# A decoder layer on one core: branch merge and output product in one stage, and their weights split in the first stage

## Chip, cores and metric

One core of a Trainium2 chip runs the whole program. The metric is the device time of one execution in microseconds (us), median of three runs.

## What is computed

The reference is one decoder layer over 2048 tokens of width 1024, in float32. Cut to the parts that the text needs:

```python
h = layer_norm(x, ln_in_g, ln_in_b)
proj = h @ w_in                                    # 1024 x 5120: 16 column tiles for mixers, 24 for gates
y_a, y_b, y_c = conv(...), stick_breaking_attention(...), spatial_gating(...)   # (2048, 256) each
gates = sigmoid(gate_logits.reshape(b, s, 3, d) + b_gate)
merged = sum(gates[:, :, i] * (branches[i] @ w_br[i]) for i in range(3))
mix = merged @ w_o                                 # 1024 x 1024
h = layer_norm(DEEPNORM_ALPHA * h + mix, ln_mix_g, ln_mix_b)
ffn = moe_ffn(h, w_router, router_bias, w_gate, w_up, w_down)    # 16 experts in 4 groups, top-2 in one group
h = layer_norm(DEEPNORM_ALPHA * h + ffn, ln_ffn_g, ln_ffn_b)
```

## The kernel before

Every large product keeps float32 accuracy by a split: an operand is a high part, rounded to the type float32r, plus a low part, the rest. A product is three matmuls: high x high, high x low, low x high. ScalarE (ACT) makes high parts with a copy, VectorE (DVE) or GpSimd (POOL) makes low parts with a subtraction. All engines run their instructions in order and wait on semaphores. Each stage is a function with one block, at whose end all engines meet.

1. `norm_and_project` (L141): the first layer norm, transposition of h, and the 16 column tiles of the projection that are no gates. The first two tiles run with the norm; then a loop over j = 1 to 7 does two tiles (b = 0, 1) each, and for each tile four units (t = 0 to 3, `TT`) of 512 tokens. A unit is `product_unit` (L63): 8 x 3 = 24 matmuls of 512 columns, into accumulator t of four. ACT evacuates it (L287), SP stores it.
2. In the same loop the expert weights are split ahead of time and kept in DRAM (`ex_split`), a chunk of 128 x 1024 at a time (`Presplit`, L109 to L138). POOL issues the load of `ps_raw` (L122); ACT waits for it and for the last store, and makes the high part (L129); POOL subtracts (L135), issues the store of `ps_pair` (L137), and then the next load. `ps_raw` and `ps_pair` exist once. ACT does `high_chunk` (L312) behind the evacuations of t = 1 and t = 3: four chunks in one pass of the loop, 28 in all.
3. `gates_and_local_mixers` (L402): half of the gate tiles, two of the mixers, and 12 more chunks (8 of them queries and keys). `attention_and_gates` (L745): attention and the other gate tiles.
4. `merge_branches`: loads and splits w_br, and goes over 4 blocks of 512 tokens (t) and 8 column tiles (m). A step is 18 matmuls of 512 columns (L1282 to L1284) into one of two accumulator sets; DVE multiplies three results by the gates (L1257) and adds (L1263); SP stores the merged row in DRAM and loads the next gates (ring of 4). The branch outputs y are split into double buffers.
5. `mix_out`: splits w_o, and goes over 16 tiles of 128 tokens: loads the merged rows, splits them, 48 matmuls of 512 columns (L1502 to L1504), residual, statistics (L1480), power for the reciprocal root on POOL (L1404), `normalise` (L1488), scale and shift on POOL (L1409, L1411), transposition (L1527) and the router product (L1516).
6. `dispatch` and `experts`: routing and the grouped experts.

Of the kernel before, what the change touches and what calls it, by code (L numbers as in the profile page):

```python
# [14 lines left out]
P = 128  # L15
D = 1024
# [17 lines left out]
N_CHUNKS = EG * GUC  # L34
LOCAL_GATES = 12
QK_CHUNKS = 8
FIRST_QK = 2 * (GATES - 2) + 1
# [103 lines left out]
def norm_and_project(nc, sem, x, ln_g, ln_b, h_dram, w_tiles, w_raw, w_hi, w_lo, w_loaded, w_high, w_split,  # L141
# [8 lines left out]
    with ExitStack() as ctx:  # L150
# [48 lines left out]
        with nc.Block() as block:  # L199
# [49 lines left out]
            def _(pool):  # L249
# [881 lines left out]
def merge_branches(nc, sem, projT, yT, w_br, w_raw, w_loaded, mergedT, w_o, w_o_raw, w_o_loaded):  # L1131
# [5 lines left out]
    WP = 4  # L1137
    rows_of = lambda i: slice(i * KB, (i + 1) * KB)
    part_of = lambda i: slice(i * (D // WP), (i + 1) * (D // WP))
    sem.phase()  # L1140
    with ExitStack() as ctx:
        sb = lambda n, s, dt=F32: ctx.enter_context(nc.sbuf_tensor(n, s, dt))
        w_hi = sb("mb_w_hi", [P, B * KB, D], F32R)
        w_lo = sb("mb_w_lo", [P, B * KB, D], F32R)
        y_raw = sb("mb_y_raw", [P, B * KB, NT])
        y_hi = sb("mb_y_hi", [P, 2, B * KB, NT], F32R)
        y_lo = sb("mb_y_lo", [P, 2, B * KB, NT], F32R)
        gate = sb("mb_gate", [P, 4, B, NT])
        part = sb("mb_part", [P, 2, B, NT])
        acc = ctx.enter_context(nc.psum_tensor("mb_acc", [P, 2, B, NT], F32))  # L1150
        y_loaded = [sem(f"mb_y_loaded{i}") for i in range(B)]
        gate_loaded = [sem(f"mb_gate_loaded{b}") for b in range(4)]
        w_hi_done = sem("mb_w_hi_done")
        w_lo_done = sem("mb_w_lo_done")
        y_hi_done = sem("mb_y_hi_done")
        y_lo_done = sem("mb_y_lo_done")
        product_done = sem("mb_product_done")
        gated = sem("mb_gated")
        summed = sem("mb_summed")
        stored = [sem(f"mb_stored{b}") for b in range(2)]  # L1160
        gates_dram = projT[GATES:COLS].rearrange("(i m) p s -> m p i s", i=B)
        n_items = TT * KT

        with nc.Block() as block:

            @block.sync
            def _(sp):
                def load_y(t):
                    for i in range(B):
                        sp.dma_start(y_raw[:, rows_of(i)], yT[:, rows_of(i), bass.ds(t * NT, NT)]  # L1170
                                     ).then_inc(y_loaded[i], 16)

                def load_gates(t, m):
                    sp.dma_start(gate[:, m % 4], gates_dram[m, :, :, bass.ds(t * NT, NT)]
                                 ).then_inc(gate_loaded[m % 4], 16)

                sp.dma_start(w_raw[:], w_br).then_inc(w_loaded, 16)
                load_y(0)
                for m in range(4):
                    load_gates(0, m)  # L1180
                for b in range(2):
                    sp.sem_inc(stored[b], 16)
                with sp.Fori(0, TT // 2) as j:
                    for b in range(2):
                        t = 2 * j + b
                        for m in range(KT):
                            n = t * KT + m
                            if m == 0:

                                sp.wait_ge(y_lo_done, B * (t + 1))  # L1190
                                load_y((t + 1) % TT)
                            sp.wait_ge(summed, 2 * n + 2)
                            sp.dma_start(mergedT[m, :, bass.ds(t * NT, NT)], part[:, m % 2, 0]
                                         ).then_inc(stored[m % 2], 16)
                            if m % 4 == 3:
                                row = bass.ds(KT // TT * t + m // 4, 1)
                                sp.dma_start(w_o_raw[:, row], w_o[:, row]).then_inc(w_o_loaded, 16)

                            ahead = t if m < KT - 4 else (t + 1) % TT
                            load_gates(ahead, (m + 4) % KT)  # L1200
                for b in range(2):
                    sp.wait_ge(stored[b], 16 * (n_items // 2) + 16)
                for b in range(4):
                    sp.wait_ge(gate_loaded[b], 16 * (n_items // 4 + 1))
                for i in range(B):
                    sp.wait_ge(y_loaded[i], 16 * (TT + 1))
                sp.wait_ge(w_o_loaded, 16 * KT)
                sem.clear_last_phase(sp)

            @block.scalar  # L1210
            def _(act):
                def y_high(t, b):
                    for i in range(B):
                        act.wait_ge(y_loaded[i], 16 * (t + 1))
                        nc.scalar.copy(y_hi[:, b, rows_of(i)], y_raw[:, rows_of(i)]).then_inc(y_hi_done, 1)

                act.wait_ge(w_loaded, 16)
                for i in range(WP):
                    nc.scalar.copy(w_hi[:, :, part_of(i)], w_raw[:, :, part_of(i)]).then_inc(w_hi_done, 1)
                    if i == 0:  # L1220
                        y_high(0, 0)
                with act.Fori(0, TT // 2) as j:
                    for b in range(2):
                        t = 2 * j + b
                        act.wait_ge(product_done, t * KT + 1)
                        y_high(t + 1, 1 - b)

            @block.vector
            def _(dve):
                def y_low(t, b):  # L1230
                    for i in range(B):
                        r = rows_of(i)
                        dve.wait_ge(y_hi_done, B * t + i + 1)
                        nc.vector.tensor_tensor(y_lo[:, b, r], y_raw[:, r], f32(y_hi[:, b, r]), ALU.subtract  # L1234
                                                ).then_inc(y_lo_done, 1)

                dve.sem_inc(gated, 2 * B)
                for i in range(WP):
                    r = part_of(i)
                    if i == 1:  # L1240
                        y_low(0, 0)
                    dve.wait_ge(w_hi_done, i + 1)
                    nc.vector.tensor_tensor(w_lo[:, :, r], w_raw[:, :, r], f32(w_hi[:, :, r]), ALU.subtract
                                            ).then_inc(w_lo_done, 1)
                with dve.Fori(0, TT // 2) as j:
# [879 lines left out]
```

## Time and profile before

| | us |
|---|---|
| median of 3 runs (2093.56 to 2094.74) | 2094.12 |
| the profiled execution | 2092.35 |
| its span | 2090.8 |
| TensorE busy | 1862.8 (89%) |
| VectorE busy | 823.4 (39%) |
| ScalarE busy | 502.5 (24%) |
| GpSimd busy | 572.2 (27%) |

The span goes from the first to the last instruction. Busy shares are averages over stages with different limits, so the stages are looked at one by one. A matmul's own length (0.39 us for 512 columns) is longer than the distance from start to start of matmuls in a row, since they are pipelined; work is counted by that distance. In a line of time "[1.82 <-DMA ps_raw<-gu_w_in]" means that the engine was idle for 1.82 us before this instruction, and that a DMA into `ps_raw` ended it. PEclk is the granted clock of TensorE as a share of 2.4 GHz.

### The profile page before, as it was taken

Reading aid. Unit: us, or ns where it says so; the run is one execution under the profiler, and the core shown is the slowest. Engines: PE = TensorE matmul, PEld = TensorE weight load, DVE = VectorE, ACT = ScalarE, POOL = GpSimd, SP = SyncE. Lnnn points to the kernel's source line nnn. Section 1 sums busy time; section 2 is a strip of 40 time slices with the busy share of each in tenths; the row PEclk is TensorE's granted clock in tenths of the full one; section 3 lists DMA queues with packets and bytes.
Section 4 is the critical chain, followed back from the end, with each engine's and each line's share of the span. In section 5 each row is a group of like instructions: output and inputs, shape, how many; then the busy total and the mean of one; then the engine's idle time right before and its main releaser. Section 6 shows DMA issues by size and latency. Waiting matters only on the chain. (4 is left out here: it accounts for less than half of the span.)

```text
span 2090.8 us, 25189 instructions
## 1 busy us (share of the span) xinstructions
PE 1862.8 (89%) x8520; PEld 1484.5 (71%) x8521; DVE 823.4 (39%) x1230; ACT 502.5 (24%) x754; POOL 572.2 (27%) x529
## 2 busy tenths in 40 slices
PE   3799999969999999999999958858999449999996
PEld 3588888858778778878787846647888436766673
DVE  6710101012323246656666647655333302333232
ACT  1222222232333234444444420002111001101110
POOL 5612333322232211111111000003444322433443
PEclk9899999989999999999999979979999669999998
DMA  6546666656465542223121078884333561524410
GB/s 228 194 152 221 219 210 216 217 190 231 165 232 196 183 142 66 87 78 97 61 85 58 28 241 255 265 247 142 121 119 102 194 262 40 202 90 172 171 48 31
DMA packets 137372, 327.07 MB, mean 156 GB/s; under 512 B 17744, under 2 KB 42960, under 8 KB 127440
## 3 DMA queue, kind: packets, MB, share of 16 engines
q1 hardware_dynamic: 118880, 242.11, 34.4%
q0 software_dynamic: 18416, 83.96, 11.9%
q8 instruction: 46, 0.75, 0.2%
q14 instruction: 30, 0.25, 0.0%
HBM read 196.91 MB, written 130.69 MB: 157 GB/s over the span
## 5 line engine op out<-in xcount | busy, mean ns | idle before, releaser
L60 DVE TENSOR_TENSOR w_lo<-w_raw,w_hi 128x1024 fp32r<-128x1024 f32 x40 | 66.4, 1660 | 432.3 <-ACT w_hi L54 393.5
L68 PE MATMUL np_acc<-hT_hi,w_hi 128*128 128x512 f32 (+1 forms) x512 | 203.3, 397 | 4.4 <-DVE hT_lo L327 3.4
L1086 DVE TENSOR_TENSOR_SCAN at_s<-at_s 128x512 f32<-128x512 f32 (+3 forms) x160 | 175.1, 1095 | 70.7 <-POOL at_s L897 40.8
L69 PE MATMUL np_acc<-hT_lo,w_hi 128*128 128x512 f32 (+1 forms) x512 | 201.9, 394 | 0.0
L70 PE MATMUL np_acc<-hT_hi,w_lo 128*128 128x512 f32 (+1 forms) x512 | 201.8, 394 | 0.0
L68 PE MATMUL gm_acc<-hT_hi,w_hi 128*128 128x512 f32 x384 | 154.2, 402 | 15.9 <-ACTq L610 15.9
L68 PE MATMUL at_acc<-hT_hi,w_hi 128*128 128x512 f32 x384 | 152.2, 396 | 5.8 <-PEq L488 5.8
L70 PE MATMUL at_acc<-hT_hi,w_lo 128*128 128x512 f32 x384 | 151.7, 395 | 0.0
L69 PE MATMUL at_acc<-hT_lo,w_hi 128*128 128x512 f32 x384 | 151.5, 395 | 0.0
L69 PE MATMUL gm_acc<-hT_lo,w_hi 128*128 128x512 f32 x384 | 150.9, 393 | 0.0
L70 PE MATMUL gm_acc<-hT_hi,w_lo 128*128 128x512 f32 x384 | 150.7, 392 | 0.0
L1969 PE MATMUL ex_y<-dn_raw,ex_hT_sb 128*128 x304 | 133.7, 593 | 1.2 <-DVE ex_o L1992 1.2
L1934 PE MATMUL ex_gu<-gu_w,ex_xT_hi 128*128 x304 | 128.0, 421 | 5.1 <-DVE ex_xT_lo L1982 5.1
L135 POOL TENSOR_TENSOR ps_pair<-ps_raw,ps_pair 128x1024 fp32r<-128x1024 f32 x28 | 66.9, 2389 | 210.2 <-ACT ps_pair L129 210.2
L1502 PE MATMUL mo_out<-mo_w_hi,mo_m_hi 128*128 128x512 f32 x256 | 103.2, 403 | 22.9 <-DVE mo_m_lo L1462 22.9
L1090 DVE TENSOR_TENSOR at_b_lo<-at_t_ps,at_b_hi 128x512 fp32r<-128x512 f32 (+3 forms) x160 | 93.3, 603 | 72.1 <-ACT at_b_hi L939 71.9
L1936 PE MATMUL ex_gu<-gu_w,ex_xT_hi 128*128 x304 | 120.0, 395 | 0.0
L1935 PE MATMUL ex_gu<-gu_w,ex_xT_lo 128*128 x304 | 119.9, 394 | 0.0
L1282 PE MATMUL mb_acc<-mb_y_hi,mb_w_hi 128*128 128x512 f32 x192 | 80.6, 420 | 42.6 <-DVE mb_y_lo L1234 22.9
L68 PEld LDWEIGHTS np_acc<-hT_hi,w_hi 128*128 128x128 f32 x512 | 97.6, 191 | 25.9 <-issue 4.2
L939 ACT CAST at_b_hi<-at_t_ps 128x512 fp32r<-128x512 f32 (+3 forms) x160 | 79.8, 526 | 147.8 <-PE at_y_ps L1034 128.8
L70 PEld LDWEIGHTS np_acc<-hT_hi,w_lo 128*128 128x128 f32 x512 | 97.7, 191 | 20.6
(205 smaller groups left out, 3586.7 us busy)
## 6 DMA issues: line engine op xcount, KB each, us to landing
ex_split_scratch<-ps_pair POOLq DMA_DIRECT2D x32, 1024.0 KB, 5.4
gu_w<-ex_split_scratch SPq DMA_DIRECT2D x32, 1024.0 KB, 9.3
mb_gate<-projT_scratch SPq DMA_DIRECT2D x36, 768.0 KB, 8.0
w_raw<-w_in_in SPq DMA_DIRECT2D x40, 512.0 KB, 4.6
ps_raw<-gu_w_in POOLq DMA_DIRECT2D x32, 512.0 KB, 6.1
projT_scratch<-np_out SPq DMA_DIRECT2D x64, 256.0 KB, 2.5
projT_scratch<-gm_out SPq DMA_DIRECT2D x48, 256.0 KB, 2.7
projT_scratch<-at_out SPq DMA_DIRECT2D x48, 256.0 KB, 2.4
```

What stands on the lines that cost most here:

```text
L68: nc.tensor.matmul(out, w_hi[:, b, w], hT_hi[:, k, x], start=k == 0, stop=False)
L69: nc.tensor.matmul(out, w_hi[:, b, w], hT_lo[:, k, x], start=False, stop=False)
L70: last = nc.tensor.matmul(out, w_lo[:, b, w], hT_hi[:, k, x], start=False, stop=k == KT - 1)
L939: nc.scalar.copy(b_hi[:, u % RB, left(u):NT], t_ps[:, u % TB, left(u):NT]).then_inc(high_done, 1)
L1086: nc.vector.tensor_tensor_scan(x, x, x, start, ALU.mult, ALU.min).then_inc(scanned, 1)
L1090: nc.vector.tensor_tensor(b_lo[:, u % RB, left(u):NT], t_ps[:, u % TB, left(u):NT], f32(b_hi[:, u % RB, left(u):NT]), ALU.subtract).then_i ...
L1282: nc.tensor.matmul(out, w_hi[:, ik, c], y_hi[:, b, ik], start=k == 0, stop=False)
L1502: nc.tensor.matmul(o, m_hi[:, b, k], w_hi[:, k, x], start=k == 0, stop=False)
L1934: nc.tensor.matmul(gu_ps[:, c], xT_hi[:, i], w(0, cols), start=i == 0, stop=False)
L1935: nc.tensor.matmul(gu_ps[:, c], xT_lo[:, i], w(0, cols), start=False, stop=False)
L1936: last = nc.tensor.matmul(gu_ps[:, c], xT_hi[:, i], w(1, cols), start=False, stop=i == GUC - 1)
L1969: last = nc.tensor.matmul(y[:, c], hT_sb[:, e], w.rearrange("p o n -> p (o n)"), start=e == 0, stop=e == EG - 1)
```

## The change

`merge_branches` and `mix_out` become one stage, `merge_and_mix`, over 8 blocks of 256 tokens. The merged rows stay in SBUF: DVE multiplies by the gates and adds two, POOL adds the third, ACT makes the high part, POOL the low part. TensorE interleaves the merge steps of block t with the output product of the two tiles of block t-1. The accumulators of the output product are one set of two banks. w_br and w_o aren't loaded raw and split here; they are 14 more chunks of the split in the first stage, which does 6 chunks for each pair of column tiles instead of 4, and are loaded split (twice the bytes).

```diff
-FIRST_QK = 2 * (GATES - 2) + 1
+PER_PAIR = 6
+FIRST_QK = PER_PAIR * (GATES // 2 - 1) + 1
...
                 with pool.Fori(EARLY // 2, GATES // 2) as j:
-                    for i in range(4):
-                        n = 4 * (j - EARLY // 2) + i
+                    for i in range(PER_PAIR):
+                        n = PER_PAIR * (j - EARLY // 2) + i
                         low_chunk(pool, ps, n, n + 1)
...
                             evacuate(t, TT * m + t + 1, uses(m, t))
-                            if t % 2 == 1:
-                                high_chunk(act, ps, 4 * (j - EARLY // 2) + 2 * b + t // 2)
+                            if t < PER_PAIR // 2:
+                                high_chunk(act, ps, PER_PAIR * (j - EARLY // 2) + PER_PAIR // 2 * b + t)
```

The queues of the new stage (B = 3 branches, BT = 256, NB = 8 blocks, GR = HR = 4). SP:

```diff
+                def load_y(t):
+                    if t > 0:
+                        sp.wait_ge(merge_done, KT * t)
+                    for i in range(B):
+                        sp.dma_start(f32(y_lo[:, rows_of(i)]), yT[:, rows_of(i), t * BT:(t + 1) * BT]
+                                     ).then_inc(y_loaded[i], 16)
+                def load_gate(n):
...
+                    if n >= GR:
+                        sp.wait_ge(m_split, n - GR + 1)
...
+                load_y(0)
+                load_w_br(0)
+                for n in range(GR):
+                    load_gate(n)
+                for x in range(1, D // PART):
+                    load_w_br(x)
+                for k in range(KT):
+                    sp.dma_start(f32(w_o[:, k]), split_w[W_O_CHUNK + k]).then_inc(w_o_loaded, 16)
...
+                for t in range(NB + 1):
+                    a = 2 * (t - 1)
+                    for m in range(KT):
+                        if t < NB:
+                            load_gate(KT * t + m + GR)
+                        if m == 1:
+                            store_h2(a - 2)
+                        if m == 2 and t < NB:
+                            load_h(2 * t)
+                        if m == 5:
+                            store_h2(a - 1)
+                    if t + 1 < NB:
+                        load_y(t + 1)
+                    if t < NB:
+                        load_h(2 * t + 1)
```

POOL, ACT, DVE and TensorE:

```diff
+                    for m in range(KT):                      # POOL
+                        n = KT * t + m
+                        if t < NB:
+                            add_third(n)
+                            if m > 0:
+                                merged_low(n - 1)
...
+                        if m == 1 and t >= 2:
+                            affine(a - 1)
+                        if m == 4 and t >= 1:
+                            rstd(a)
+                        if m == 5 and t >= 1:
+                            affine(a)
+                    if t < NB:
+                        merged_low(KT * t + KT - 1)
...
+                    for m in range(KT):                      # ACT
+                        if t < NB:
+                            merged_high(KT * t + m)
+                        if m == 3:
+                            copy_turned(a - 1, 0)
+                            copy_turned(a - 1, 1)
+                    if t + 1 < NB:
+                        y_highs(t + 1)
+                    copy_turned(a, 0)
+                    copy_turned(a, 1)
...
+                    for m in range(KT):                      # DVE
+                        if t < NB:
+                            gate_products(KT * t + m)
+                        if m == 0 and t >= 2:
+                            normalise(a - 1)
+                        if m == 1 and t >= 1:
+                            add_residual(a, 0)
+                        if m == 3 and t >= 1:
+                            add_residual(a, 1)
+                            statistics(a)
+                        if m == 4 and t >= 1:
+                            normalise(a)
+                    if t + 1 < NB:
+                        y_low(t + 1)
+                    if t >= 1:
+                        add_residual(a + 1, 0)
+                        add_residual(a + 1, 1)
+                        statistics(a + 1)
...
+                    step(0)                                  # TensorE
+                    route(a - 2)
+                    step(1)
+                    mix(a, 0)
+                    step(2)
+                    step(3)
+                    turn(a - 1, 0)
+                    mix(a, 1)
+                    turn(a - 1, 1)
+                    step(4)
+                    route(a - 1)
+                    for m in range(5, KT):
+                        step(m)
+                    mix(a + 1, 0)
+                    turn(a, 0)
+                    mix(a + 1, 1)
+                    turn(a, 1)
```

`step` is a merge step: 18 matmuls of 256 columns, with a wait for the gate products of two steps before. `mix` is 24 matmuls of 512 columns, half the width of a tile's output product. `turn` is four transposes; it waits for ACT's `copy_turned` of the turn before. `route` is the router product of a tile. `affine` is the scale and the shift of a whole tile.

## Rows read from the trace of the kernel before

**Rows 1.** Windows: us, busy us (x instructions) of PE, PEld, DVE, ACT, POOL; PEclk, DMA share, GB/s.

```profile
255.00:299.00 44.00, 44.00 (x196) 36.41 (x194) 5.68 (x3) 11.27 (x15) 14.48 (x13) 1.00 0.64 215
423.70:439.50 15.80, 0.00 (x0) 0.00 (x0) 0.00 (x0) 1.57 (x2) 3.60 (x6) 0.63 0.42 151
...
1231.00:1394.60 163.60, 143.79 (x576) 114.54 (x576) 117.74 (x171) 17.73 (x16) 0.00 (x0) 0.92 0.88 265
...
1417.40:1629.40 212.00, 212.00 (x1082) 179.66 (x1083) 85.11 (x126) 31.11 (x31) 90.58 (x45) 0.99 0.35 113
1629.40:1647.60 18.20, 13.97 (x72) 12.82 (x70) 3.04 (x6) 3.47 (x6) 5.27 (x4) 0.59 0.15 59
```

**Rows 2.** Timeline of SP's queue (start us, us, what), first issues of merge and dispatch.

```profile
1216.40 0.34 SPq L1177 DMA_DIRECT2D w_br_raw<-w_br_in  x1
...
1647.58 0.35 SPq L1607 DMA_DIRECT2D dp_bias<-router_bias_in  x1
```

**Rows 3.** Timeline of ACT in the first stage, loop start, middle and end.

```profile
124.44 0.59 ACT L287 COPY np_out<-np_acc 128x512 f32<-128x512 f32 x1 [5.17 <-PE np_acc L70]
129.88 0.59 ACT L287 COPY np_out<-np_acc 128x512 f32<-128x512 f32 x1 [4.85 <-PE np_acc L70]
130.36 1.05 ACT L129 CAST ps_pair<-ps_raw 128x1024 fp32r<-128x1024 f32 x1
...
142.39 1.05 ACT L129 CAST ps_pair<-ps_raw 128x1024 fp32r<-128x1024 f32 x1 [1.05 <-DMA ps_raw<-gu_w_in]
...
273.87 1.05 ACT L129 CAST ps_pair<-ps_raw 128x1024 fp32r<-128x1024 f32 x1 [1.96 <-DMA ps_raw<-gu_w_in]
...
284.58 1.05 ACT L129 CAST ps_pair<-ps_raw 128x1024 fp32r<-128x1024 f32 x1 [1.79 <-DMA ps_raw<-gu_w_in]
...
426.28 1.04 ACT L129 CAST ps_pair<-ps_raw 128x1024 fp32r<-128x1024 f32 x1 [2.06 <-DMA ps_raw<-gu_w_in]
```

**Rows 4.** Timeline of POOL in the first stage, one chunk.

```profile
267.74 0.54 POOL L122 DMA_DIRECT2D ps_raw<-gu_w_in  x1 [0.16 <-issue]
275.00 2.40 POOL L135 TENSOR_TENSOR ps_pair<-ps_raw,ps_pair 128x1024 fp32r<-128x1024 f32 x1 [6.72 <-ACT ps_pair L129]
...
278.69 0.56 POOL L122 DMA_DIRECT2D ps_raw<-gu_w_in  x1
```

**Rows 5.** Timeline of PE, second stage, first and thirteenth matmul after the idle gap.

```profile
439.53 0.77 PE L68 MATMUL gm_acc<-hT_hi,w_hi 128*128 128x512 f32 x1 [15.93 <-ACTq L610]
...
444.79 0.44 PE L68 MATMUL gm_acc<-hT_hi,w_hi 128*128 128x512 f32 x1
```

**Rows 6.** Timeline of PE in the attention stage, around two matmuls of 256 columns.

```profile
763.01 0.28 PE L1034 MATMUL at_y_ps<-at_b_hi,at_dv 128*128 128x256 f32 x1
...
763.25 0.39 PE L68 MATMUL at_acc<-hT_hi,w_hi 128*128 128x512 f32 x1
```

**Rows 7.** Groups by line and shape: out<-in xcount, busy us, mean ns, idle before.

```profile
L1502 PEld LDWEIGHTS mo_out<-mo_w_hi,mo_m_hi 128*128 128x128 f32 x256 | 48.6, 190 | 32.6 <-DVE mo_m_lo L1462 23.3
...
L705 DVE TENSOR_TENSOR gm_fb<-gm_fT,gm_bias 128x256 f32<-128x256 f32 x16 | 6.7, 418 | 33.1 <-PE gm_fT L651 33.1
...
L1411 POOL TENSOR_TENSOR mo_h<-mo_h,mo_b 128x1024 f32<-128x1024 f32 x16 | 48.7, 3044 | 1.3
L1876 POOL TENSOR_TENSOR ex_o<-ex_o,ex_g 128x1024 f32<-128x1024 f32 x19 | 45.4, 2388 | 19.0 <-DVE ex_o L2005 19.0
...
L577 POOL TENSOR_TENSOR gm_vn<-gm_vn,gm_b 128x256 f32<-128x256 f32 x16 | 12.6, 784 | 1.3
```

**Rows 8.** Timeline of DVE in the output product, one tile's residual and normalise.

```profile
1506.64 0.69 DVE L1475 SCALAR_TENSOR_TENSOR mo_x<-mo_h,mo_out 128x512 f32<-128x512 f32 x1 [5.49 <-PE mo_out L1504]
...
1509.73 0.81 DVE L1488 TENSOR_SCALAR mo_x<-mo_x,mo_mv 128x1024 f32<-128x1024 f32 x1 [0.67 <-POOL mo_mv L1404]
```

**Rows 9.** Windows as in rows 1: large pieces alone, then pieces of 2 KB.

```profile
1220.00:1225.00 5.00, 0.00 (x0) 0.00 (x0) 0.00 (x0) 0.00 (x0) 0.00 (x0) 0.50 1.04 447
...
1231.00:1240.00 9.00, 9.00 (x28) 7.17 (x29) 8.73 (x8) 5.17 (x4) 0.00 (x0) 0.68 0.97 285
```

More of the change, by code:

```diff
@@ L1201, in _ @@
[L1201 to L1226, printed above, removed]
@@ L1440, in _, with y_highs, merged_high @@
-                steps(act, step)
+                def y_highs(t):
+                    if t > 0:
+                        act.wait_ge(merge_done, KT * t)
+                    for i in range(B):
+                        act.wait_ge(y_loaded[i], 16 * (t + 1))
+                        nc.scalar.copy(y_hi[:, rows_of(i)], f32(y_lo[:, rows_of(i)])).then_inc(y_high, 1)
+                def merged_high(n):
+                    t, m = divmod(n, KT)
+                    act.wait_ge(summed, n + 1)
+                    if t >= 2:
+                        act.wait_ge(mix_done, 4 * (t - 1))
+                    nc.scalar.copy(m_hi[:, t % 2, m], gate[:, n % GR, 0]).then_inc(m_high, 1)
@@ new lines, in copy_turned @@
+                def copy_turned(x, part):
+                    if x < 0:
+                        return
+                    act.wait_ge(turned, 2 * x + part + 1)
+                    if x > 0:
+                        act.wait_ge(logit_done, x)
+                    nc.scalar.copy(h2T[:, 4 * part:4 * part + 4], tp[:]).then_inc(h2T_done, 1)
+                y_highs(0)
+                for t in range(NB + 1):
+                    a = 2 * (t - 1)
+                    for m in range(KT):
[8 more added lines that the diff above has]
+                    copy_turned(a, 1)
@@ L1530, in _, with merge_step @@
-                steps(pe, step)
+                def merge_step(n):
+                    t, m = divmod(n, KT)
+                    if t == 0 and m % 2 == 0:
+                        pe.wait_ge(w_br_loaded[m // 2], 32)
+                    if n >= 2:
+                        pe.wait_ge(gated, B * (n - 1))
+                    c = slice(m * P, (m + 1) * P)
+                    for i in range(B):
+                        if m == 0:
+                            pe.wait_ge(y_split, B * t + i + 1)
+                        o = acc[:, n % 2, i]
+                        for k in range(KB):
+                            x = i * KB + k
+                            nc.tensor.matmul(o, w_br[:, x, 0, c], y_hi[:, x], start=k == 0, stop=False)
+                            nc.tensor.matmul(o, w_br[:, x, 0, c], y_lo[:, x], start=False, stop=False)
+                            last = nc.tensor.matmul(o, w_br[:, x, 1, c], y_hi[:, x], start=False, stop=k == KB - 1)
+                    last.then_inc(merge_done, 1)
@@ new lines, in turn @@
+                def turn(x, part):
+                    if x < 0:
+                        return
+                    pe.wait_ge(h2_done, x + 1)
+                    if 2 * x + part > 0:
+                        pe.wait_ge(h2T_done, 2 * x + part)
+                    for k in range(4):
+                        cols = slice((4 * part + k) * P, (4 * part + k + 1) * P)
+                        last = nc.tensor.transpose(tp[:, k], h[:, x % HR, cols], ident[:])
+                    last.then_inc(turned, 1)
```

503 lines of the change are left out of this document (192 added, 311 removed).

## The prediction

> **What bounds the kernel now.** I read the windows by stage first [rows 1]. TensorE is busy all of the time inside the projection loop (44.0 of 44.0 us) and in the output product (212.0 of 212.0), and 143.8 of 163.6 us in the merge. Between stages it stands still: 15.8 us behind the first one, and 22.8 between merge (ends 1394.6) and output product (starts 1417.4). The change is aimed at this last gap. From the first issue on SP's queue in the merge to that in dispatch lie 1647.58 - 1216.40 = 431.2 us [rows 2], the time that the new stage has to beat.
>
> Then I look at a part that seems to cost nothing, the weight chunks split in the background of the first stage. On ACT's line of time each `high_chunk` in the middle of the loop has a wait in front that a DMA ends ("<-DMA ps_raw") [rows 3]: ACT is there before the data. The chain of a chunk [rows 3, 4]: load issued 267.74, cast 273.87 (6.1 us for issue and transfer), POOL's subtraction 275.00, and store and next load issued by 278.69. Since `ps_raw` and `ps_pair` are single, no two chunks overlap: 10.9 us each. TensorE's beat for two units is the distance of two evacuations, 2 x 5.44 = 10.9 us (124.44 to 129.88 for one unit of 24 matmuls, 0.227 us each) [rows 3]. Two periods of different origin are equal here, and TensorE's busy share of 100% hides the second. From the first cast (130.36) to the last (426.28) are 27 steps, 10.96 us each [rows 3].
>
> **Part 1: 14 more chunks in the first stage.** For each pair of column tiles the chain goes from 4 to 6 chunks, 6 x 10.96 = 65.8 us against TensorE's 8 x 5.44 = 43.5. `high_chunk` stands in ACT's in-order queue between the evacuations; queued behind it are the next evacuations and `high_w`, and TensorE waits for them: it can run at most four accumulators ahead, and then goes at the chain's rate. The loop gets 42 chunks. The first cast moves from behind the evacuation of t=1 to behind that of t=0, to 124.9; the last comes 41 x 10.96 = 449.4 later, at 574.3 instead of 426.3: **+148 us**. What follows the last cast (subtraction, DMAs, the 15.8 us to the next stage) stays. Bounds: with the shortest step, 10.7 (273.87 to 284.58), +137; with the first one, 12.0 (130.36 to 142.39), +191, which one step alone shows. TensorE's low clock would not bind: a unit that starts cold does 12 starts in 5.3 us [rows 5] and the other 12 at 0.227, 8 us in all, and ACT frees an accumulator about every 10.9. The second stage keeps its 12 chunks: nothing.
>
> **Part 2: merge and output product in one stage.** *Matmuls.* The merge issues 1152 with 256 columns for 576 with 512. Pairs of 256 columns stand in the attention stage, 0.24 us for two starts [rows 6]; I take 0.119: 137.1 us for 130.8, +6. Bounds: no gain is possible with the columns the same; if in a long series the weight load shows, 0.190 [rows 7], +82. I stay with 0.119, the same shape. In the output product 212.0 - 768 x 0.227 = 37.7 us go to the transposes and router products of 14 tiles, 2.7 each [rows 1]. So a block of 256 tokens is 144 x 0.119 + 96 x 0.227 + 2 x 2.7 = 17.1 + 21.8 + 5.4 = 44.4 us of TensorE, eight of them 355.
>
> *A new wait: the reload of y.* `y_lo` and `y_hi` are single. `load_y(t+1)` stands on SP behind the `load_gate` of the last step, and that waits until POOL has split all eight merged rows. I walk a block from its step 0. The fourth product group, `mix_half(a, 1)`, ends at 21.7 us. Residual, statistics and power take 3.1 until `normalise` can start [rows 8]; in between stand a gate product with its sum, four DVE operations of 0.4, and two of POOL, 0.8 each [rows 7]: 28.4. Then `normalise` and the next gate product, 30.9; POOL: two small ones, 32.4, `affine` with 2 x 2.39 [rows 7], 37.2, and five or six small ones: 41.4. The y loads come behind 1.2 MB of gates, of which the first is issued at 39.2: 2.0 MB at 0.30 MB/us (265 GB/s at a share of 0.88 in the merge [rows 1]) and some 2 us of latency, 47.5 to 48. ACT's last cast of y, and behind it in ACT's queue `copy_turned(a, 0)`: 49.3. TensorE has done step 7 at 32.5 and has two mix halves and a turn of 11.4 us left: free at 43.9. It waits 5.4 us in `turn(a, 1)`, and step 0 of the next block is queued behind. In the merge it lost 163.6 - 19.8 idle - 130.8 = 13 us to a mean clock of 0.92 [rows 1] beside such waits; I add 2.5 for a block. Six blocks of 52.3 and one without reload of 44.4: 358.
>
> *Start.* SP issues all weights, 14.7 MB, ahead of `load_gate(4)`; with y, rows and six gates it is 18.9 MB. 9.4 MB of it have rows of 4 KB, at 447 GB/s [rows 9] 21 us; 9.5 MB have pieces of 1 KB, for which I take the 0.30 of 2 KB pieces, 32 us: landed at 54. TensorE does steps 0 to 5 while the columns arrive and then stands; steps 6 and 7 cold, the chain through DVE, POOL, ACT, POOL, and the reload of y with nothing to hide it come to 23: block 1 starts at **77**. Bounds: 67 (all at 447) to 92 (1 KB pieces at two thirds of that rate).
>
> The Trainium skill ("DMA: Bandwidth & Descriptors", Specifications) puts line rate at transfers of 512 B and more. By that all would move at 447 and block 1 would start 10 us earlier. The rows speak against it: pieces of 2 KB moved at 285 GB/s with the DMA engines at 0.97, the large ones at 447 with 1.04 [rows 9].
>
> *End.* Behind block 7: four mix halves 21.8, two tiles' turns and routers 5.4, a wait of 1; then from the last product to dispatch 18.2 as now [rows 1]: 46.4. Sum: 77 + 358 + 46 = 481 against 431: **+50 us**. What is removed (the trip of the merged rows through DRAM, both splits, one stage's start) lies in the 431 that go.
>
> POOL's add beside DVE's subtraction of two SBUF operands took 3.04 us, elsewhere 2.39 [rows 7]. The skill ("SBUF — State Buffer", SBUF: two separate sides) has GpSimd and such a DVE operation lock each other out for a whole instruction. Taken so for both halves of `affine`, 1.3 us a block come to the wait for y, 8 us in all. DVE's operations beside it are mostly gate products with one operand in PSUM, so the sum goes without.
>
> **Sum.** Span 2090.8 + 148 + 50 = 2289. The profiled run took 2092.35, 1.6 more than its span, and the median of the runs is 1.8 above that: **2292 us**.
>
> **Rivals.**
> A. *The merged stage runs at TensorE's rate*: weights in by 40 us, y in time. For it: the 355 us; against it: the order of SP's and ACT's queues. 60 + 7 x 44.4 + 46 = 417, that is 14 less than now: 2228. Chance 0.14.
> B. *Matmuls of 256 columns show their weight load in series*: 1152 x 0.071 = 82, less what it covers of the waits (up to 32): 2342 to 2374. 0.06.
> C. *The chain speeds up, since SP's transfers thin out* (the other side). With a step of 7.3 us, TensorE's own beat for six chunks, the first stage costs nothing, and with A the kernel is faster: 2090.8 - 14 + 3.4 = 2080. It decides from there. Against it: in a step 4.8 us are engine time and issue, and the DMA share is only 0.64 [rows 1], so there is little to be relieved. 0.03.
> D. *A part of it*: a step of 9 us gives 124.9 + 369 = 494, +68: 2212. 0.04.
> E. *TensorE is cold for whole pairs in the first stage*: 8 x 24 x 0.43 = 82 us a pair against 65.8, seven times: 2406. It needs every unit cold; runs of 10.9 us in a pair speak against it. 0.03.
>
> The forecast has 0.70. Range: from A to inside of B, **2225 to 2350**. Within 0.2% (about what a measurement of this kernel can tell from no change) 0.01, faster 0.03, slower 0.96.
>
> **What would show it.** Chunk subtractions (L135 now) still 10.7 to 11.1 us apart, 42 of them, and ACT's waits for `ps_raw` longer; TensorE busy about two thirds of that loop, its granted clock below 1. In the merged stage: starts of 256 columns 0.12 apart; TensorE idle for 20 us or more in the first block until gates land; then some 5 us in each block, ended by ACT's copy of turned rows or by y. It is wrong if the chunk step is under 10 us, if blocks take 45 us, or if the stage is shorter than 431.

## Result, and the profile of the changed kernel

| | before | after |
|---|---|---|
| median of 4 runs | 2094.43 us (2093.56 to 2095.84) | 2303.84 us (2299.68 to 2305.24) |
| ratio after / before | | 1.0996, 95% interval 1.0977 to 1.1015 |
| span of the profiled run | 2090.8 | 2303.7 |
| first cast of a chunk to start of the second stage | 130.4 to 439.5 | 124.3 to 584.4 |
| second stage and attention | 776.9 | 780.0 |
| merged stage, first issue to dispatch | 431.2 | 495.9 |
| dispatch to the end | 443.2 | 443.4 |

The forecast was 2292 us in a range of 2225 to 2350. Of the 212.9 us by which the span grew, 144.8 lie in the first stage, 64.7 in the merged one and 3.1 between them.

Page of the changed kernel, busy time, then the slices of TensorE and its clock:

```profile
PE 1920.8 (83%) x9096; PEld 1550.0 (67%) x9097; DVE 783.7 (34%) x1307; ACT 507.2 (22%) x828; POOL 704.9 (31%) x699
...
PE   4798777873899998999999962888888917999996
...
PEclk9999888886899999999999986899998958999998
```

TensorE's row has two valleys, slices 4 to 10 (the first stage) and 24 to 32 (the merged one). Its busy time grew by only 58 us (1862.8 before), the time by 213: most of the growth is idleness. Windows of both stages, columns as in [rows 1]:

```profile
124.00:570.00 446.00, 341.16 (x1320) 270.45 (x1318) 27.05 (x13) 81.80 (x110) 142.79 (x123) 0.88 0.55 192
1364.40:1388.00 23.60, 10.20 (x64) 10.00 (x65) 5.72 (x14) 2.66 (x5) 3.12 (x5) 0.65 1.00 312
1388.00:1420.00 32.00, 5.75 (x47) 5.40 (x45) 2.07 (x7) 0.81 (x2) 2.86 (x4) 0.66 1.02 402
...
1445.00:1800.00 355.00, 311.03 (x1905) 283.21 (x1905) 155.14 (x329) 45.78 (x96) 145.88 (x145) 0.91 0.39 109
```

In the loop of the first stage, where it was busy in all of a window [rows 1], TensorE is now busy 341 of 446 us. On ACT's line of time the casts of chunks answer to [rows 3]; they now have 9 us of waiting in front where there were 1 to 2:

```profile
124.30 1.05 ACT L133 CAST ps_pair<-ps_raw 128x1024 fp32r<-128x1024 f32 x1
135.92 1.05 ACT L133 CAST ps_pair<-ps_raw 128x1024 fp32r<-128x1024 f32 x1 [6.08 <-DMA ps_raw<-split_w_in]
146.53 1.05 ACT L133 CAST ps_pair<-ps_raw 128x1024 fp32r<-128x1024 f32 x1 [9.08 <-DMA ps_raw<-split_w_in]
...
569.99 1.04 ACT L133 CAST ps_pair<-ps_raw 128x1024 fp32r<-128x1024 f32 x1 [8.89 <-DMA ps_raw<-split_w_in]
```

From the first to the last of these casts are 41 steps of 10.87 us. The groups of the page say the same: ACT waits 360 us for raw chunks (first and second stage together), and TensorE waits 81 us for ACT's evacuation of an accumulator into `np_out`.

```profile
L72 PE MATMUL np_acc<-hT_hi,w_hi 128*128 128x512 f32 (+1 forms) x512 | 220.4, 430 | 84.5 <-ACT np_out L291 81.1
...
L133 ACT CAST ps_pair<-ps_raw 128x1024 fp32r<-128x1024 f32 x54 | 56.4, 1045 | 360.3 <-DMA ps_raw<-split_w_in 360.3
```

TensorE's line of time, first the start of the second stage ([rows 5] before), then blocks 0 and 1 of the merged stage, then the end of block 2:

```profile
584.37 0.77 PE L72 MATMUL gm_acc<-hT_hi,w_hi 128*128 128x512 f32 x1 [39.08 <-ACTq L614]
...
1375.64 0.58 PE L1453 MATMUL mm_acc<-mm_y_hi,mm_w_br 128*128 128x256 f32 x1 [19.62 <-DMA mm_w_br<-ex_split_scratch]
...
1421.18 0.55 PE L1453 MATMUL mm_acc<-mm_y_hi,mm_w_br 128*128 128x256 f32 x1 [27.43 <-DVE mm_gate L1384]
...
1440.92 0.55 PE L1453 MATMUL mm_acc<-mm_y_hi,mm_w_br 128*128 128x256 f32 x1 [13.41 <-DVE mm_y_lo L1377]
...
1546.22 1.09 PE L1481 MATMUL mm_tp<-ident,mm_h 128*128 128x128 f32 x4 [7.53 <-ACT mm_h2T L1350]
```

The merged stage begins with SP's first issue at 1364.39 and ends with dispatch's first at 1860.30. Block 0 waits for w_br, then 27 us for the gates behind all the weights, then for y; block 1 starts at 1440.92. Blocks 1 to 6 each hold a wait of 6.7 to 7.5 us near their end, named as ACT's copy. What the copy stood behind shows on the lines of POOL, SP's queue and ACT, the same block:

```profile
1533.41 1.44 POOL L1289 TENSOR_TENSOR mm_m_lo<-mm_gate,mm_m_hi 128x256 fp32r<-128x256 f32 x2
...
1533.21 0.48 SPq L1238 DMA_DIRECT2D h_scratch<-mm_h  x1
1534.18 1.15 SPq L1224 DMA_DIRECT2D mm_gate<-projT_scratch  x2
1535.38 2.31 SPq L1215 DMA_DIRECT2D mm_y_lo<-yT_scratch  x3
...
1543.67 1.92 ACT L1335 CAST mm_y_hi<-mm_y_lo 128x512 fp32r<-128x512 f32 x3 [9.78 <-DMA mm_y_lo<-yT_scratch]
1545.50 0.58 ACT L1350 COPY mm_h2T<-mm_tp 128x512 f32<-128x512 f32 x1
```

### The profile page after: what moved, and what is told of

It reads as the page before. It is cut to its first block and busy times, and to the rows that moved or that the text cites. A ratio compares the mean times of both kernels' runs of the same rounds, so it can differ in the third digit from the quotient of the medians.

```text
span 2303.7 us, 26173 instructions
## 1 busy us (share of the span) xinstructions
PE 1920.8 (83%) x9096; PEld 1550.0 (67%) x9097; DVE 783.7 (34%) x1307; ACT 507.2 (22%) x828; POOL 704.9 (31%) x699
## 5 line engine op out<-in xcount | busy, mean ns | idle before, releaser
L72 PE MATMUL np_acc<-hT_hi,w_hi 128*128 128x512 f32 (+1 forms) x512 | 220.4, 430 | 84.5 <-ACT np_out L291 81.1
L73 PE MATMUL np_acc<-hT_lo,w_hi 128*128 128x512 f32 (+1 forms) x512 | 214.4, 419 | 0.0
L74 PE MATMUL np_acc<-hT_hi,w_lo 128*128 128x512 f32 (+1 forms) x512 | 213.3, 417 | 0.0
L139 POOL TENSOR_TENSOR ps_pair<-ps_raw,ps_pair 128x1024 fp32r<-128x1024 f32 x42 | 99.7, 2374 | 296.1 <-ACT ps_pair L133 296.1
L72 PE MATMUL gm_acc<-hT_hi,w_hi 128*128 128x512 f32 x384 | 155.0, 404 | 39.1 <-ACTq L614 39.1
L72 PEld LDWEIGHTS np_acc<-hT_hi,w_hi 128*128 128x128 f32 x512 | 105.8, 207 | 119.1 <-ACT np_out L291 92.5
L1453 PE MATMUL mm_acc<-mm_y_hi,mm_w_br 128*128 128x256 f32 x384 | 119.9, 312 | 64.0 <-DVE mm_gate L1384 28.8
L72 PE MATMUL at_acc<-hT_hi,w_hi 128*128 128x512 f32 x384 | 152.2, 396 | 5.8 <-PEq L492 5.8
L133 ACT CAST ps_pair<-ps_raw 128x1024 fp32r<-128x1024 f32 x54 | 56.4, 1045 | 360.3 <-DMA ps_raw<-split_w_in 360.3
L1453 PEld LDWEIGHTS mm_acc<-mm_y_hi,mm_w_br 128*128 128x128 f32 x384 | 82.2, 214 | 65.6 <-issue 41.2
L74 PEld LDWEIGHTS np_acc<-hT_hi,w_lo 128*128 128x128 f32 x512 | 105.1, 205 | 24.0
L73 PEld LDWEIGHTS np_acc<-hT_lo,w_hi 128*128 128x128 f32 x512 | 106.0, 207 | 21.9
```

The costliest lines, as they stand in the source:

```text
L72: nc.tensor.matmul(out, w_hi[:, b, w], hT_hi[:, k, x], start=k == 0, stop=False)
L73: nc.tensor.matmul(out, w_hi[:, b, w], hT_lo[:, k, x], start=False, stop=False)
L74: last = nc.tensor.matmul(out, w_lo[:, b, w], hT_hi[:, k, x], start=False, stop=k == KT - 1)
L133: ps.nc.scalar.copy(ps.pair[:, 0], ps.raw[:]).then_inc(ps.high, 1)
L139: ps.nc.gpsimd.tensor_tensor(ps.pair[:, 1], ps.raw[:], f32(ps.pair[:, 0]), ALU.subtract).then_inc(ps.low, 1)
L1453: nc.tensor.matmul(o, w_br[:, x, 0, c], y_hi[:, x], start=k == 0, stop=False)
```

## Experiments

Parts are compared by stage, since the stages that an edit doesn't touch differ by up to 5 us from one profile to the next. "Second stage starts" is TensorE's first matmul in it; the merged stage is timed from SP's first issue to dispatch's. Numbers 1 to 8 are one run each, so differences of a few us between them show nothing by themselves; numbers 9 to 12 have 4 to 11 runs, with their ratio to the kernel before.

**1. The chunks alone.** In the kernel before:

```diff
+PER_PAIR = 6
...
-                    for i in range(4):
+                    for i in range(PER_PAIR):
...
-                            if t % 2 == 1:
+                            if t < PER_PAIR // 2:
```

> The kernel before, with nothing changed but the first stage: 6 chunks for each pair of column tiles, 42 in the loop, so w_br and w_o are split there; merge and output product still load and split them themselves and don't use the result. Theory (the chain of single buffers sets the loop, 10.9 us for each chunk): the second stage starts 145 us later than before, at 584, and the whole takes 2094 + 145 = 2239. Rival (the first stage's loss needs the new stage's reads or memory layout): under 2110. Rival (the extra time in the first stage is given back later, since TensorE has been idle there and its clock is fresh): 2239 less 20 or more.

Measured: 2236.11 us. The second stage starts at 582.60, 143.1 later than before; old merge and output product take 431.0. The first stage's loss is the chain's alone and nothing of it comes back. A window of the loop of this kernel is the changed kernel's again:

```profile
124.00:570.00 446.00, 340.20 (x1320) 268.65 (x1318) 27.01 (x13) 83.40 (x111) 143.09 (x124) 0.89 0.55 192
```

**2. The merged stage alone.**

```diff
-PER_PAIR = 6
+PER_PAIR = 4
-W_BR_CHUNK = EX_CHUNKS
+W_BR_CHUNK = 0
```

> The changed kernel with 4 chunks for each pair, as before; w_br and w_o are not split at all, and the new stage reads 14 chunks of the expert weights in their place, with the same shapes and bytes, so its output is another. Theory (two costs that add up, +145 in the first stage and +65 in the new one): first issue of the merged stage to dispatch 496 us, the whole 2304 - 145 = 2159, 65 above before. Rival (the new stage alone is a gain, and only the splitting loses): under 2094. Rival (the two costs interact): further than 10 us from 2159.

Measured: 2159.58 us; second stage from 440.30, merged stage 1220.27 to 1713.38 = 493.1. The two costs add up: 142 for the chunks (chunks_only minus 2094.4) and 65 for the stage make 2301 of 2304. A run of the kernel before beside these two took 2097.39; counted from that, the two costs are 139 and 62, and the sum is 2298. Second stage and attention take 780.0 here too, 3.1 more than before, though their code is the old one. The second stage alone has it: 297.1 to 298.7 us in the five kernels with the merged stage and the old chunk code, 293.5 to 295.6 in the kernel before and in experiments 1 and 3. Why, no run tells.

**3. Five chunks a pair.** Experiment 1 with another number:

```diff
-PER_PAIR = 6
+PER_PAIR = 5
```

> The kernel before with 5 chunks for each pair in the first stage (35 in the loop; the 7 extra ones are weights that nobody reads), single buffers as they are. Theory (the loop takes the longer of TensorE's beat and 10.8 us a chunk, so it costs from the 29th chunk on, in a straight line): half of the loss of 42 chunks, the second stage starts 73 us later, at 512, the whole 2168. Rival (the first stage still has room and the loss begins in between): under 2130. Rival (the loss grows faster than the chunks, by contention): over 2190 is not reached by 35 if 42 gave 2236, so the two rivals can't both hold; under 2130 decides.

Measured: 2167.31 us. The second stage starts at 439.5 with 28 chunks, at 513.3 with 35 and at 582.6 with 42: 10.5 and 9.9 us for each further chunk, a straight line from the 29th on. The first stage had no room left at all before the change.

**4. Two buffers for the chunks.** In the changed kernel:

```diff
 def low_chunk(pool, ps, n, b, turn):
+    pool.wait_ge(ps.stored[1 - b], 16 * turn + 16)
+    load_chunk(pool, ps, n + 1, 1 - b)
     pool.wait_ge(ps.high, n + 1)
...
-    load_chunk(pool, ps, ahead)
```

> The changed kernel with two buffers for the chunks: the raw chunk is loaded into the place of its low part, POOL issues the load of the next chunk ahead of its wait for this one's high part, and subtracts in place. To make room, the gate tiles' results in the second stage have two buffers instead of four. Chunks and bytes as in the changed kernel. Theory (latencies in series: 6.1 us for load, 1.1 cast, 2.9 subtraction and issue, and the store, which now has to land ahead of the next load of its buffer): two chunks in about 16, 7.9 each, 42 of them 332 us instead of 456; the second stage starts near 465 instead of 584, the whole takes 2304 - 120 = 2184. Rival (the DMA engines' rate sets the chain): the step stays above 10 and the whole at 2290 or more. Rival (ACT's or POOL's queue sets it): the same, with ACT or POOL busy in the gaps.

Measured: 2206.32 us; the second stage starts at 489.65, 94.7 earlier. Right in kind, but 22 less than the theory's 120 (2184). POOL's line of time shows the chain:

```profile
256.44 2.40 POOL L141 TENSOR_TENSOR ps_pair<-ps_pair 128x1024 fp32r<-128x1024 f32 x1
259.51 0.57 POOL L144 DMA_DIRECT2D ex_split_scratch<-ps_pair  x1 [0.67 <-POOL ps_pair L141]
264.35 0.53 POOL L126 DMA_DIRECT2D ps_pair<-split_w_in  x1 [4.27 <-DMA ex_split_scratch<-ps_pair]
264.90 2.40 POOL L141 TENSOR_TENSOR ps_pair<-ps_pair 128x1024 fp32r<-128x1024 f32 x1
```

Behind every store POOL waits 4.3 us until it has landed, before it may issue the next load: 2.40 + 0.67 + 0.57 + 4.27 + 0.53 = 8.44 us a chunk. The store that single buffers had beside the load now stands in POOL's queue. The DMA engines moved 242 GB/s in this loop where the changed kernel moves 192, so their rate was not what held the chain. The second stage and attention took 772.6, 7 less than the changed kernel's.

**5. y loaded a block ahead.** In the changed kernel:

```diff
+        y_raw = sb("mm_y_raw", [P, B * KB, BT])
...
-                        sp.wait_ge(merge_done, KT * t)
+                        sp.wait_ge(y_split, B * t)
...
+                        if m == 3 and t + 1 < NB:
+                            load_y(t + 1)
...
-                    if t + 1 < NB:
-                        load_y(t + 1)
```

> The changed kernel with a buffer of its own for the raw branch outputs y, loaded in the middle of the block before; casts and subtractions still wait for the last merge step. Theory (the reload of y sets the end of each block, 7.5 us of idle time and 2.5 of low clock, and 12 in the first block): block starts 45 us apart instead of 54.5, the whole 6 x 9.5 + 10 = 67 less, 2237. Rival (the wait goes over to the next in line, the scale and shift of a tile on POOL or the copies of turned rows on ACT): blocks of 52 to 54, the whole above 2285.

Measured: 2238.45 us, merged stage 425.9 instead of 495.9. Blocks start 44.47 us apart, and the waits of 43 us in all before the turned rows are gone. TensorE's waits by line in this stage, changed kernel and then this one (columns: waited for, us in total, times, longest):

```profile
PE mm_tp L1481 <- ACT mm_h2T L1350: 43.4, 7, 7.5
```

```profile
PE mm_acc L1454 <- DVE mm_gate L1385: 26.5, 2, 25.2
...
PE mm_tp L1482 <- ACT mm_h2T L1351: 0.8, 1, 0.8
```

The stage is 70 us shorter, of which 43 are these waits and 9 the first wait for y (13.4, now 4.4); the clock came back with them. A window over the blocks of this kernel has it at 0.98, where the changed kernel's window from 1445 had 0.91:

```profile
1434.00:1786.00 352.00, 341.72 (x2141) 307.46 (x2141) 174.03 (x356) 49.06 (x105) 169.14 (x160) 0.98 0.42 121
```

**6. ACT's copy ahead of the casts.**

```diff
+                    copy_turned(a, 0)
                     if t + 1 < NB:
                         y_highs(t + 1)
-                    copy_turned(a, 0)
                     copy_turned(a, 1)
```

> The changed kernel with ACT's copy of the first turned rows ahead of its casts of y, so the transposes that TensorE stood before aren't behind the y loads any more. Theory (the reload of y is what is late; the copy only stands behind it in ACT's queue): TensorE does the four transposes during the wait and then stands at the next block's first merge step for the same data, now ended by DVE's low part of y; at most 1.5 us for each of 6 blocks, the whole 2295 to 2304. Rival (the order of ACT's queue is the cost): 7 us for each block, 2262.

Measured: 2300.09 us, merged stage 487.2, 8.7 less, which is the 1.5 us a block of the theory. The instruction in front of which TensorE stands is another, and the wait is still there:

```profile
1542.56 0.55 PE L1453 MATMUL mm_acc<-mm_y_hi,mm_w_br 128*128 128x256 f32 x1 [6.24 <-DVE mm_y_lo L1377]
```

So the copy that the profile named as releaser was itself only queued behind the late load.

**7. w_o behind the gates.**

```diff
-                for k in range(KT):
-                    sp.dma_start(f32(w_o[:, k]), split_w[W_O_CHUNK + k]).then_inc(w_o_loaded, 16)
...
                             load_gate(KT * t + m + GR)
+                        if t == 0:
+                            sp.dma_start(f32(w_o[:, m]), split_w[W_O_CHUNK + m]).then_inc(w_o_loaded, 16)
```

> The changed kernel with the loads of w_o issued one by one behind the gate loads of block 0, instead of ahead of them all. Bytes are the same. Theory (the start is held by what stands ahead of the fifth gate load in SP's queue, a wait of 27 us, and behind it by the sum of the transfers): the gates come 20 us earlier, but y of block 1 and all of w_o have still to come behind the same bytes, so block 1 starts 5 to 20 us earlier; the whole 2284 to 2299, taken 2292. Rival (transfers alone set the start): within 3 us of 2304. Rival (the order alone set it): 27 less, 2277.

Measured: 2299.26 us; by stage 483.6, 12.3 less. The whole is only 4.6 less, since the merged stage begins 4.6 us later and dispatch to the end takes 1.9 more, both in code that the edit leaves alone; so it is the stage that speaks for the theory. The two waits of the first block trade places:

```profile
1404.91 0.55 PE L1453 MATMUL mm_acc<-mm_y_hi,mm_w_br 128*128 128x256 f32 x1 [4.76 <-DVE mm_gate L1384]
1435.34 0.55 PE L1453 MATMUL mm_acc<-mm_y_hi,mm_w_br 128*128 128x256 f32 x1 [23.38 <-DVE mm_y_lo L1377]
```

The gates' wait fell from 27.4 to 4.8, y's rose from 13.4 to 23.4: block 1 starts 66.4 after the first issue instead of 76.5.

**8. The 14 chunks in the second stage.** Experiment 4 with:

```diff
-PER_PAIR = 6
+PER_PAIR = 4
...
+    places = [(q, v) for q in range(TT) for v in range(PER * TT) if v % 2 == 1 or (v == 10 and q in (1, 2))]
```

(q is the block of the second stage, v the unit in it.)

> The kernel with two buffers for the chunks, but 4 chunks for each pair in the first stage as before, and the 14 others in the second stage, two chunks for each gate tile. Theory (a chunk is free as long as TensorE's beat between chunks is longer than the chain: 10.9 us are there in both stages, 8.5 are needed): the first stage ends as before, the second stage keeps the 7 us that it gained with two buffers, the whole 2206 - 95 + 45 x 0 - 0 = 2304 - 145 - 7 = 2152. Rival (POOL, which waits for each chunk in order, delays the second stage's normalisation and so TensorE): the second stage 10 to 40 us longer, 2162 to 2192.

Measured: 2174.43 us; the rival holds. The second stage took 314.3 us (434.55 to 748.84), before 294.8. The first stage ends 5 us earlier than before, but in the second a queue that has work of its own waits for chunks (rows under number 9, whose second stage is the same).

**9. Three mendings together** (experiments 5, 7 and 8).

> The changed kernel with three edits together: raw y loaded a block ahead, w_o behind the gates, and the 14 chunks in the second stage with two buffers. Theory (the change loses by two covers that were used up and a reload, not by the merging of the stages): 2304 - 70 (y) - 12 (start) - 152 (chunks) = 2070, that is 24 faster than before, ratio 0.989. Rival (the edits take the same time twice, since a wait taken away uncovers the next): 2090 or more.

Measured: 2099.92 us, ratio 1.0019 (1.0010 to 1.0028): not the gain expected. The rival's number holds, but not its reason: the three edits alone took off 65.4, 4.6 and 129.4 us, which from 2303.84 gives 2104, so they do add up. What the theory had too high is mainly number 8 (152 us for 129). The merged stage takes 421.9, 9 less than before, but the second stage takes 314.2. TensorE's waits in the second stage, by line:

```profile
PE at_acc L72 <- PEq L498: 13.4, 1, 13.4
PE gm_acc L72 <- ACTq L623: 11.7, 1, 11.7
PE gm_vc_ps L677 <- issue: 9.5, 2, 4.8
```

The first is the end of the stage, 5.8 before: the last chunk's store holds the block's end. The second is the stage's start, less than the 15.9 of before. The third comes twice, at the starts of blocks 2 and 3, where POOL still waits for the last chunk's store and does the differences (L579) behind it. The profile calls this wait "issue"; in the code TensorE waits there for these differences, and it goes on at 596.79, POOL's ending at 596.69:

```profile
590.39 0.54 POOL L595 DMA_DIRECT2D ps_pair<-split_w_in  x1 [8.06 <-DMA ex_split_scratch<-ps_pair]
...
594.74 1.95 POOL L579 TENSOR_TENSOR gm_vT<-gm_vT 128x1024 f32<-128x1024 f32 x1
```

**10. The chunks spread by those rows**, in the kernel of number 9.

```diff
+FIRST_CHUNKS = 35
...
-                with act.Fori(EARLY // 2, GATES // 2) as j:
+                first_at = {8 * n // 5: n for n in range(FIRST_CHUNKS)}
+                for j in range(EARLY // 2, GATES // 2):
...
+    places = [(q, v) for q in range(TT) for v in (1, 3, 5, 7, 9) if (q, v) != (TT - 1, 9)]
```

> The kernel with the three edits together, with the chunks spread otherwise: with two buffers a chunk takes 8.5 us, so the first stage has room for 5 in each pair (8.7 us of TensorE time each), and the second gets 19 instead of 26, none of them behind a normalisation that TensorE waits for; for that ACT's and POOL's loops over the pairs are written out. Theory (of the 19.5 us that the second stage was longer than before, 9.5 are TensorE's wait for POOL's differences at two block starts and 7.5 the last chunk's end ahead of the attention): first stage as before, second stage 295 to 300 us, merged stage 422: 2100 - 14 = 2086, ratio 0.996. Rival (8.7 us are too few for a chain of 8.5, and TensorE waits in the first stage): 10 to 20 us lost there, 2095 to 2105. Rival (the second stage's length comes from the DMA load): no gain, 2100.

Measured: 2072.43 us, ratio 0.9885 (0.9868 to 0.9901), better than the kernel before, and 14 us better than the theory. First stage to 429.25, where the theory had it as before (439.5); second 292.3 for 295 to 300; merged 423.7. TensorE's loop is full again, its clock whole, at 251 GB/s:

```profile
124.00:420.00 296.00, 296.00 (x1308) 245.18 (x1307) 25.48 (x13) 77.43 (x103) 120.05 (x103) 1.00 0.69 251
```

TensorE's wait at the start of the second stage is shorter than before as well, 6.7 for 15.9 us [rows 5].

**11 and 12. What merging is worth.** The kernel before got the first two stages of number 10, and number 10 ran beside it.

```diff
+FIRST_CHUNKS = 31
...
+    places = [(q, v) for q in range(TT) for v in (1, 5, 9) if q < 3]
```

> The kernel before, merge and output product apart as they were, with what the mended version has in the first two stages: two buffers for the chunks, loops over the pairs written out, chunks spread (31 in the first stage's loop, 9 in the second, none in its last block), two buffers for the gate tiles' results. No chunk of w_br or w_o. Theory (the mended version gains 13 us in the first two stages and 7.5 by merging the two others): 2096 - 13 = 2083, ratio 0.994, and about 8 to 11 slower than the mended version. Rival (merging gives nothing, the first two stages all): 2072, as the mended version. Rival (the gain of the first two stages hangs on the new order of weights): within 4 us of 2096.

> The mended version once more, beside the kernel before with the same first two stages, so that the two are compared on one chip. Theory: 2072 again, ratio 0.9885 within 0.002, and 8 to 11 us below the other. Rival: no difference between the two, then merging is worth nothing.

Measured: 2076.96 us, ratio 0.9912 (0.9898 to 0.9925), and 2072.90, ratio 0.9894 (0.9879 to 0.9909). Its first stage ends with a wait of 4.0 us where 15.9 stood:

```profile
427.20 0.77 PE L69 MATMUL gm_acc<-hT_hi,w_hi 128*128 128x512 f32 x1 [4.02 <-ACTq L620]
```

So by the medians 18 of the 22 us come from the first two stages, less than the rival's all. The theory had 13, and so have the profiles: the merge begins at 1203.28 instead of 1216.40, and 12.3 of that stand at the end of the first stage. Between the two versions lie 4 us by the medians, where the theory had 8 to 11, and 7.5 by the spans of the profiled runs (2078.1 and 2070.6); the intervals overlap, so the size of this gain is open. By stage the merged stage takes 431.4 - 420.8 = 10.6 us less, with the splitting of its weights moved out of it, and the extra chunks take 2.2 of it in the first stage (429.41 against 427.20). Two buffers, spreading and the place of the last chunk were never run apart.

## Why the prediction was right, and where it was off

No step but one missed by more than a few us; that one is the reload of y.

**The bound.** The chunk chain as a second period equal to TensorE's was the right reading of [rows 3, 4]. Experiments 1 and 3 show it as a cause: each further chunk costs 10 to 10.5 us.

**Part 1.** Predicted 42 chunks at 10.96 us, +148; measured 10.87 and +144.8. The stretch from the last cast to the next stage, forecast to stay, was 14.4 us (before 439.5 - 426.3 = 13.3). That TensorE's low clock would not bind was right: the clock fell to 0.88 in that window while ACT's wait set the pace. TensorE was busy 76% of that window and not the two thirds forecast, since its instructions took longer at the lower clock (430 ns for the first matmul of a group, L72; 397 before). Rivals C, D and E fell with it.

**Part 2, matmuls.** Predicted 0.119 us for 256 columns. In the changed kernel they start 0.12 apart at full clock and 0.21 right behind a wait:

```profile
1493.88 0.42 PE L1453 MATMUL mm_acc<-mm_y_hi,mm_w_br 128*128 128x256 f32 x1
1494.09 0.41 PE L1454 MATMUL mm_acc<-mm_y_lo,mm_w_br 128*128 128x256 f32 x1
...
1526.79 0.28 PE L1453 MATMUL mm_acc<-mm_y_hi,mm_w_br 128*128 128x256 f32 x1
1526.91 0.28 PE L1454 MATMUL mm_acc<-mm_y_lo,mm_w_br 128*128 128x256 f32 x1
```

Rival B fell. Where nothing waits, a block takes 44.47 us (experiment 5) for 44.4 predicted.

**Part 2, reload of y.** The place was right, the size too small: this is the step that missed. The prediction had 5.4 us of wait and 2.5 of low clock for each of six reloads, blocks of 52.3 us. Block 1 starts at 1440.92 and block 7 at 1761.47, so six blocks took 53.4 each, and their waits 7.1 each (42.6 in all). The clock shows against experiment 5, where y isn't late: there the same six blocks took 265.9 us, here 320.6, and 12.0 of the difference are not the waits; block 7 with the end took 92.4 there and 98.8 here. Nothing reloads y in block 7; it runs at a clock of 0.88 behind the last wait, in experiment 5 at 1.00:

```profile
1761.47:1812.00 50.53, 50.10 (x290) 45.81 (x288) 22.78 (x49) 5.79 (x13) 22.67 (x22) 0.88 0.28 84
```

Together 18.4 us, 3.1 for each reload. A reload cost 7.1 + 3.1 = 10.2 us and not 7.9, nearly 14 us in six, almost all of the stage's miss (+64.7 for +50). Why the wait was longer: POOL's last low part ends 42.4 us into the block (1534.85; predicted 41.4), and the y loads, given 6.5 us from there, landed 8.8 later, at 1543.67. The DMA engines were full in between, at the 0.30 MB/us that the prediction took:

```profile
1535.00:1543.00 8.00, 3.69 (x17) 2.72 (x15) 0.00 (x0) 0.00 (x0) 0.00 (x0) 0.89 0.98 307
```

So the rate was right and the bytes were not. The step counted gates and y, 2.0 MB. It left out the store of a finished tile, 0.5 MB, which SP issues among the gates at 1533.21, and the load of a tile's rows, 0.5 MB, issued right behind y at 1539.03. No run took these two out alone.

**Part 2, start.** Block 1 was put at 77 and started at 76.5, with the gates in at 55.6 (1420) for 54. That is closer than its terms were, so in part luck. Pieces of 1 KB, priced at 0.30, moved 0.35 once under way; the transfers with w_o among them, priced at 0.447, moved 0.41; and the first 5.6 us, for which nothing was set aside, moved only 0.19:

```profile
1364.40:1370.00 5.60, 0.00 (x0) 0.00 (x0) 1.38 (x2) 1.23 (x2) 0.97 (x2) 0.50 0.72 194
1372.00:1388.00 16.00, 10.20 (x64) 10.00 (x65) 3.65 (x11) 0.81 (x2) 2.14 (x3) 0.72 1.10 349
1392.00:1420.00 28.00, 1.75 (x15) 1.54 (x13) 0.05 (x1) 0.01 (x1) 0.27 (x1) 0.61 1.01 408
```

The prediction turned down the rule of the Trainium skill that puts line rate at 512 B and more ("DMA: Bandwidth & Descriptors", Specifications), because pieces of 2 KB had moved at 285 GB/s. Here pieces of 1 KB moved at 349, faster than those, and a seventh slower than the 408 with larger pieces among them, both with the DMA engines full. So the size of the pieces isn't all that lay between 285 and 447; what else does, no run separates.

**Rival A** described the stage without its waits, 417 us; experiments 5 and 9 built it and got 425.9 and 421.9. It was no description of this kernel.

**The sum.** 2090.8 + 148 + 50 = 2289 against a span of 2303.7: -3 in the first stage, +15 in the merged one, +3 between them that no step had. That the first and the last cancel is luck.

## To carry to other kernels

Background work that shows no wait on the busy engine may still have a period just as long as its; compute the period of that chain from the lines of time of its own engines, and see how much room is left before anything is added. A releaser in the profile can be a bystander: look at what stood ahead of it in its queue. A single buffer that is reloaded at the end of a block costs the wait for its load and then the clock behind the wait (7 and 3 us here); loading half a block ahead took both away. In the mended version the larger part of the gain over the kernel before, 13 to 18 of 22 us, came from where and how the background work runs, and the smaller from merging.

## What the runs showed of the hardware

**DVE beside POOL.** The prediction priced a slower `affine` on POOL beside DVE's work (3.04 us instead of 2.39) and left the cost out. In the merged stage POOL's two operations kept their time (means of 2.40 and 2.42 us). The operation that suffers is DVE's, the sum of two SBUF operands (L1387). Its three last runs in the block, the first of them undisturbed, and `affine`:

```profile
1524.35 0.41 DVE L1387 TENSOR_TENSOR mm_gate<-mm_gate 128x256 f32<-128x256 f32 x1
...
1526.26 2.66 DVE L1387 TENSOR_TENSOR mm_gate<-mm_gate 128x256 f32<-128x256 f32 x1
1529.84 1.63 DVE L1387 TENSOR_TENSOR mm_gate<-mm_gate 128x256 f32<-128x256 f32 x1
```

```profile
1526.24 2.40 POOL L1299 TENSOR_TENSOR mm_h<-mm_h,mm_g 128x1024 f32<-128x1024 f32 x1
1528.72 2.47 POOL L1301 TENSOR_TENSOR mm_h<-mm_h,mm_b 128x1024 f32<-128x1024 f32 x1
```

The first 0.41 us is the undisturbed one. The second became 2.66: it started 0.02 behind POOL's operation and ended 0.3 behind it, at 1528.9. The third started 1.1 behind POOL's addition and ended 0.3 behind it as well. The products with one operand in PSUM between them took their 0.36 each. The Trainium skill ("SBUF — State Buffer", SBUF: two separate sides) has whichever of the two starts first hold the shared ports for its whole instruction. With that the traces agree, in both orders. In the kernel before DVE's subtraction of two SBUF operands starts first, and POOL's addition, 0.27 behind it, is the longer one, 3.25 us where 2.39 is the rule:

```profile
1512.93 1.27 DVE L1462 TENSOR_TENSOR mo_m_lo<-mo_m_raw,mo_m_hi 128x1024 fp32r<-128x1024 f32 x1 [2.38 <-ACT mo_m_hi L1430]
1513.20 3.25 POOL L1411 TENSOR_TENSOR mo_h<-mo_h,mo_b 128x1024 f32<-128x1024 f32 x1
```

So the prediction had the right pair of operations and took the order of the old kernel for the new one. By L1387's mean of 0.76 us over 64 instructions instead of 0.41 it took DVE some 22 us of the stage. No run took it away, so what it cost the whole stays open.
